# Dilated attention in head pairs, biased in PSUM, turned by the normaliser's diagonal, with part of each quad's chain behind the next quad's weight units

**Profiler page.** One profiled execution on the slowest core, in us unless ns is written; L12 is line 12 of the kernel. 1 busy time (PEld: TensorE's weight loads), 2 busy tenths in 40 slices (PEclk: granted clock), 3 DMA queues, 4 the chain that ended last, 5 costly groups with the idle time before them and its releaser, 6 DMA issues.

```text
span 3173.3 us, 43832 instructions
## 1 busy us (share of the span) xinstructions
PE 3013.8 (95%) x18740; PEld 2715.5 (86%) x18740; DVE 1782.6 (56%) x2592; ACT 1124.1 (35%) x1471; POOL 0.2 (0%) x4
## 2 busy tenths in 40 slices
PE   8987999998999989989999999899998999989898
PEld 8987998998999989978888877788887888875898
DVE  6666666665444476665555433655556555563654
ACT  4434444434333344432122323322223212244443
POOL 0000000000000000000000000000000000000000
PEclk9998999999888899999999975999999999998999
DMA  7653665666323256533433410244433444331453
GB/s 254 210 176 120 192 218 167 209 218 191 106 94 103 92 164 207 190 113 126 159 123 117 113 34 9 85 142 147 143 118 127 139 135 151 105 85 49 147 179 100
DMA packets 410167, 440.92 MB, mean 139 GB/s; under 512 B 20402, under 2 KB 371574, under 8 KB 409846
## 3 DMA queue, kind: packets, MB, share of 16 engines
q1 hardware_dynamic: 409830, 437.67, 43.3%
q10 hardware_dynamic: 144, 0.46, 0.0%
HBM read 433.11 MB, written 4.98 MB: 138 GB/s over the span
## 4 chain that ended last, share of the span: by engine, by line
PE 88%; DVE 6%; ACT 4%; issue 2%; DMA 0%; DVEq 0%; ACTq 0%; SPq 0%
PE bank L223 85%; PE bank L234 2%; ACT hi L745 1%; DVE lo L1248 1%; DVE x L1404 1%; DVE in_lo L1354 1%; ACT tmp L789 0%; ACT in_hi L779 0%; DVE tmp L1343 0%; DVE tmp L1382 0%; DVE soft L1656 0%; DVE stat L1328 0%; DVE stat L1330 0%; ACT stat L767 0%; ACT stat L769 0%
## 5 line engine op out<-in xcount | busy, mean ns | idle before, releaser
L223 PE MATMUL bank<-in_hi,hi 128*128 128x256 f32 (+1 forms) x3688 | 1184.9, 321 | 69.7 <-DVE in_lo L1354 37.4
L223 PE MATMUL bank<-in_lo,hi 128*128 128x256 f32 (+1 forms) x3688 | 1176.2, 319 | 0.0
L223 PE MATMUL bank<-in_hi,lo 128*128 128x256 f32 (+1 forms) x3688 | 1175.7, 319 | 0.0
L1248 DVE TENSOR_TENSOR lo<-raw,hi 128x2048 fp32r<-128x2048 f32 (+5 forms) x360 | 768.4, 2139 | 561.2 <-ACT hi L745 560.7
L745 ACT ACTIVATE hi<-raw 128x2048 fp32r<-128x2048 f32 (+5 forms) x360 | 642.7, 1788 | 672.5 <-PE bank L223 672.4
L223 PEld LDWEIGHTS bank<-in_hi,hi 128*128 128x128 f32 x3688 | 715.2, 194 | 123.6 <-DVE in_lo L1354 35.9
L223 PEld LDWEIGHTS bank<-in_lo,hi 128*128 128x128 f32 x3688 | 715.5, 194 | 44.0
L223 PEld LDWEIGHTS bank<-in_hi,lo 128*128 128x128 f32 x3688 | 714.7, 194 | 44.9
L223 PE MATMUL bank<-h_hi,hi 128*128 128x256 f32 (+1 forms) x1548 | 493.9, 319 | 11.5 <-DVE lo L1248 5.4
L223 PE MATMUL bank<-h_lo,hi 128*128 128x256 f32 (+1 forms) x1548 | 491.1, 317 | 0.0
L223 PE MATMUL bank<-h_hi,lo 128*128 128x256 f32 (+1 forms) x1548 | 490.9, 317 | 0.0
(11 more groups left out here) (139 smaller groups left out, 1902.3 us busy)
## 6 DMA issues: line engine op xcount, KB each, us to landing
raw<-in_ffn_w_gate SPq DMA_DIRECT2D x88, 1024.0 KB, 5.5
raw<-in_ffn_w_up SPq DMA_DIRECT2D x88, 1024.0 KB, 5.4
raw<-in_ada_w SPq DMA_DIRECT2D x72, 1024.0 KB, 5.1
raw<-in_ffn_w_down SPq DMA_DIRECT2D x61, 1024.0 KB, 5.4
raw<-in_attn_w_qkv SPq DMA_DIRECT2D x36, 1024.0 KB, 5.1
raw<-in_ffn_w_down SPq DMA_DIRECT2D x20, 768.0 KB, 4.6
raw<-in_ab_w_in SPq DMA_DIRECT2D x8, 1024.0 KB, 5.6
raw<-in_ffn_w_down SPq DMA_DIRECT2D x12, 512.0 KB, 3.5
```

Source lines behind the costliest of these rows:

```text
L223: done = self.q.e.matmul(out, lhs, rhs, start=start, stop=stop)
L1248: self.q.e.tensor_tensor(lo[:, 0:n], raw[:, 0:n], hi[:, 0:n].bitcast(F32), ALU.subtract).then_inc(*self.mark("lo_split", ("lo", j)))
```

**Timings so far.**

- time, median of 3: 3168.5 us (3167.59 to 3168.62)
- profiled execution: 3175.09 us, its span 3173.3 us
- mean granted clock of TensorE: 0.942
- PE busy: 3013.8 us, 95% of the span
- PE weight loads busy: 2715.5 us, 86%
- VectorE (DVE) busy: 1782.6 us, 56%
- ScalarE (ACT) busy: 1124.1 us, 35%
- chain that ended last: PE 88%, DVE 6%, ACT 4%, issue 2%
- HBM read: 433.11 MB, 138 GB/s over the span

**Task.**

```python
DIL_CONFIGS = ((128, 1), (512, 4), (2048, 16))     # window, dilation

def _alibi_slopes():
    n = N_DIL_GROUPS * N_HEADS                      # 48
    s = 2.0 ** (-8.0 * np.arange(1, n + 1) / n)
    return s.reshape(N_DIL_GROUPS, N_HEADS).astype(np.float32)

def _dilated_group(q, k, v, window, dilation, slopes):
    ...
    dist = (d * jnp.abs(rel)).astype(jnp.float32)
    bias = -slopes[:, None, None] * dist[None]
    scores = jnp.einsum('bdhnqe,bdhnke->bdhnqk', qs, kw) * (E ** -0.5) + bias[:, None]
    scores = jnp.where(valid, scores, MASK_VALUE)
    lse = jax.nn.logsumexp(scores, axis=-1)
    p = jnp.exp(scores - lse[..., None])
    o = jnp.einsum('bdhnqk,bdhnke->bdhnqe', p, vw)
    ...

def _dilated_attention_mixer(x, w_qkv, w_out):
    qkv = (x @ w_qkv).reshape(B, S, N_DIL_GROUPS, 3, N_HEADS, HEAD_DIM)
    ...                                             # o, lse of each group
    wts = jax.nn.softmax(jnp.stack(lses), axis=0)
    o = jnp.sum(wts[..., None] * jnp.stack(outs), axis=0)
    return o.reshape(B, S, ATTN_WIDTH).astype(x.dtype) @ w_out
```

**Patch.**

- An item is a pair of heads (j = 0, 1) and a tile of queries: 16 items in place of 32. The scores of the two heads use rows 0 to 63 and 64 to 127 of the array, issued in turn into two banks.
- The bias is one VectorE instruction over 512 columns, in place in PSUM, in place of three into SBUF (the distance tables of groups 1 and 2 are scaled beforehand). Peak and exponential read PSUM.
- The transposes are replaced by products with a diagonal matrix that holds the inverse of the softmax's sum, so that the turned weights are normalised.
- The values are computed as head dimension by queries, the two heads into the two halves of the array's columns, in one bank kept for it. The result is split into the projection's input directly; the rows' buffer and their transposes are gone.
- The work is issued by slots: one behind each weight unit, four without a unit behind each quad's ninth. A pair's scores are in slot 9, 10, 11 or 12 of its quad, its turning two slots later, its values three slots later. So two turnings and three value steps of a quad come behind the first three units of the next quad.

The core of the diff, of TensorE's (first), ScalarE's and VectorE's programs:

```diff
+class Attention:
...
+    def __init__(self, k, tag, items, begin, keys, bufs, groups):
+        self.tag, self.items, self.begin, self.keys, self.groups = tag, items, begin, keys, groups
+        self.weights, self.turned, self.k = bufs[0:4], bufs[4:8], k
+        self.slots = max(begin) + 4
+
+    def due(self, slot, after):
+        return [i for i, s in enumerate(self.begin) if s + after == slot]
+
+    def soft(self, i, j, what):
+        at = (2 * i + j) % 8
+        return self.k.m["soft"][:, what, at:at + 1]
+
+    def diagonal(self, i, j):
+        at = (2 * i + j) % 4
+        return self.k.m["exp"][:, at * P:(at + 1) * P]
+
+
 class Shared:
...
+    def dilated_attention(self):
+
+
+        items = [(hq, c, t) for hq in range(4) for c in range(2) for t in range(2)]
+        begin = [13 * hq + 9 + 2 * c + t for hq, c, t in items]
+        return Attention(self, "dil", items, begin, [512] * 16, [self.m["tmp"][:, i * 512:(i + 1) * 512] for i in range(8)],
+                         [(hq * 2 + c, t, 2) for hq, c, t in items])
 
     def na_buffers(self):
...
+
+        b = alone
+        if b is None:
+            b = self.ring.pop(0)
+            self.ring.append(b)
+        if not self.k.marks.wet:
+            self.k.use[key] = b
+        if b in self.user:
+            self.q.wait_ge(*self.at("free", self.user[b]))
+        self.user[b] = key
+        return self.m["banks"][b]
 
...
+    def attend_slot(self, att, slot, scores, values):
+        tag = att.tag
+        for i in att.due(slot, 0):
+            banks = [self.bank("scores", tag, i, j) for j in range(2)]
+            scores(att.items[i], banks, [("full", ("scores", tag, i, j)) for j in range(2)])
+        for i in att.due(slot, 2):
+            n_p = att.keys[i] // P
+            for j in range(2):
+                ps = self.bank("turned", tag, i, j)
+                self.q.wait_ge(*self.at("diagonal", tag, i, j))
+                for c in range(n_p):
+                    self.mm(ps[:, c * P:(c + 1) * P], att.weights[(2 * i + j) % 4][:, c * P:(c + 1) * P],
+                            att.diagonal(i, j), True, True,
+                            *([("full", ("turned", tag, i, j))] if c == n_p - 1 else ()))
+        for i in att.due(slot, 3):
+            group, place, places = att.groups[i]
+            if place == 0:
+                self.bank("attended", tag, group, alone=7)
+            self.q.wait_ge(*self.at("free", ("turned", tag, i, 0)))
+            self.q.wait_ge(*self.at("free", ("turned", tag, i, 1)))
+            events = [("values", tag, i)] + ([("full", ("attended", tag, group))] if place == places - 1 else [])
+            values(att.items[i], i, self.k.ps("attended", tag, group), place, events)
...
+        def scores(item, banks, events):
+            hq, c, t = item
+            qT, kT, _ = self.k.dilated_buffers(hq)
+            self.q.wait_ge(*self.at("free", ("v", "dil", hq, 2, 0, 1)))
+            for g, k0, n, col in ((0, 0, S, 0), (1, t * P, P, S), (2, t * P, P, S + P)):
+                for j in range(2):
+                    r = slice(j * HEAD, (j + 1) * HEAD)
+                    self.mm(banks[j][:, col:col + n], qT[r, g, c, t * P:(t + 1) * P], kT[r, g, c, k0:k0 + n],
+                            True, True, *([events[j]] if g == 2 else ()))
+
+        def values(item, i, out, place, events):
+            hq, c, t = item
+            v = self.k.dilated_buffers(hq)[2]
+            for n, (tile, g) in enumerate(((0, 0), (1, 0), (t, 1), (t, 2))):
+                for j in range(2):
+                    e = (2 * c + j) * HEAD
+                    self.mm(out[j * HEAD:(j + 1) * HEAD, place * P:(place + 1) * P], v[:, tile, g, e:e + HEAD],
+                            att.turned[(2 * i + j) % 4][:, n * P:(n + 1) * P], n == 0, n == 3,
+                            *(events if n == 3 and j == 1 else ()))
+
+        self.ring.remove(7)
+        slot = 0
...
         for hq in range(HEADS // 4):
             for g in range(DIL_GROUPS):
-                for which in range(2):
+                for which in range(3):
                     c0 = (g * 3 + which) * D + hq * quad
-                    self.project(("qk", hq, g, which), w_qkv[:, c0:c0 + quad], quad, x, S)
-                c0 = (g * 3 + 2) * D + hq * quad
-                self.value_rows(("dil", hq, g), w_qkv[:, c0:c0 + quad], x, 2)
-            qT, kT, v = self.k.dilated_buffers(hq)
-            self.q.wait_ge(*self.at("free", ("v", "dil", hq, 2, 0, 1)))
-
-            def scores(item, ps, event):
-                _, h, t = item
-                c, r, q0 = h // 2, (h % 2) * HEAD, t * P
-                for g, k0, n, col in ((0, 0, S, 0), (1, q0, P, S), (2, q0, P, S + P)):
-                    self.mm(ps[:, col:col + n], qT[r:r + HEAD, g, c, q0:q0 + P],
-                            kT[r:r + HEAD, g, c, k0:k0 + n], True, True, *([event] if g == 2 else ()))
-
-            def values(item):
-                _, h, t = item
-                e = slice(h * HEAD, (h + 1) * HEAD)
-                return [v[:, 0, 0, e], v[:, 1, 0, e], v[:, t, 1, e], v[:, t, 2, e]]
-
-            self.attend(("dil", hq), self.k.dilated_items(hq), scores, lambda item: 4, HEAD, values)
-        self.turn_rows("dil", 2, DC, (("dil", 3), 7))
-        self.project(("dil_out",), self.k.a["attn_w_out"][0], D, self.inputs("dil_rows", 0, S), S)
+                    if which < 2:
+                        self.project(("qk", hq, g, which), w_qkv[:, c0:c0 + quad], quad, x, S)
+                    else:
+                        self.value_rows(("dil", hq, g), w_qkv[:, c0:c0 + quad], x, 2)
+                    self.attend_slot(att, slot, scores, values)
+                    slot += 1
+            for _ in range(4):
+                self.attend_slot(att, slot, scores, values)
+                slot += 1
+        for slot in range(slot, att.slots):
+            self.attend_slot(att, slot, scores, values)
+        self.ring.append(7)
+        self.project(("dil_out",), self.k.a["attn_w_out"][0], D, self.inputs("dil_rows", S, S), S)
         self.mean("ln4", 0, self.mean_total("ln4"))
 
...
+    def attend_slot(self, att, slot, biased, scale, attended):
+        tag = att.tag
+        for i in att.due(slot, 1):
+            n = att.keys[i]
+            for j in range(2):
+                self.q.wait_ge(*self.at("neg_peak", tag, i, j))
+                self.free([("full", ("turned", tag, i - 2, j))] if i > 1 else self.tmp_free)
+                self.q.e.activation(att.weights[(2 * i + j) % 4][:, 0:n], self.k.ps("scores", tag, i, j)[:, 0:n],
+                                    ACT.Exp, bias=att.soft(i, j, 1), scale=scale,
+                                    accum_out=att.soft(i, j, 2)).then_inc(
+                    *self.mark("exp", ("exp", tag, i, j), ("free", ("scores", tag, i, j))))
+        for i in att.due(slot, 2):
+            n = att.keys[i]
+            for j in range(2):
+                self.q.wait_ge(*self.at("full", ("turned", tag, i, j)))
+                self.free([("values", tag, i - 2)] if i > 1 else self.tmp_free)
+                self.q.e.activation(att.turned[(2 * i + j) % 4][:, 0:n], self.k.ps("turned", tag, i, j)[:, 0:n],
+                                    ACT.Copy).then_inc(*self.mark("weights", ("free", ("turned", tag, i, j))))
+        for i in att.due(slot, 3):
+            group, place, places = att.groups[i]
+            if place == places - 1:
+                self.q.wait_ge(*self.at("full", ("attended", tag, group)))
+                attended(group)
+
...
+
+        def attended(chunk):
+            self.q.e.activation(self.m["in_hi"][:, chunk, tok], self.k.ps("attended", "dil", chunk)[:, 0:S],
+                                ACT.Copy).then_inc(*self.mark("in_hi", ("in_hi", "dil_rows", chunk, 1)))
+
...
                     self.project(quad, keep)
+                    self.attend_slot(att, slot, True, 1.0, attended)
+                    slot += 1
...
+    def attend_slot(self, att, slot, bias, scale, attended):
+        tag = att.tag
+        for i in att.due(slot, 0):
+            n = att.keys[i]
+            for j in range(2):
+                ps = self.k.ps("scores", tag, i, j)
+                self.q.wait_ge(*self.at("full", ("scores", tag, i, j)))
+                if bias:
+                    bias(att.items[i], j, ps, ("biased", tag, i, j))
+                    self.q.wait_ge(*self.at("biased", tag, i, j))
+                self.q.e.tensor_reduce(att.soft(i, j, 0), ps[:, 0:n], AX_X, ALU.max).then_inc(
+                    *self.mark("peak", ("peak", tag, i, j)))
+                self.q.wait_ge(*self.at("peak", tag, i, j))
+                self.q.e.tensor_scalar(att.soft(i, j, 1), att.soft(i, j, 0), -scale, None, ALU.mult).then_inc(
+                    *self.mark("neg_peak", ("neg_peak", tag, i, j)))
+        for i in att.due(slot, 1):
+            for j in range(2):
+                self.q.wait_ge(*self.at("exp", tag, i, j))
```

(114 more changed lines are left out.)

**After the run.** The kernel now needs 1.6% less time.

| | before | after |
|---|---|---|
| time, median | 3168.56 us (3167.59 to 3174.53) | 3117.48 us (3114.95 to 3124.51) |
| ratio after to before | | 0.9838, 95% interval 0.9818 to 0.9859 |
| span of the profiled execution | 3173.3 us | 3113.2 us |
| mean granted clock of TensorE | 0.942 | 0.959 |
| stretch from the first scores to the output projection | 793.40 to 1096.30: 302.9 us | 792.20 to 1044.19: 252.0 us |

The stretch that the change touches became 50.9 us shorter. The spans differ by 60 us. The other 9 us lie in code that the change left alone, 7 of them late: from the last product with the latents, ahead of the last attention mixer, to the end it is 307 us in one profile and 300 in the other.

The account below looks back on a forecast made before the run. The kernel was taken as TensorE-bound, with VectorE pacing the attention left before the units. New attention at 102 us against 139 saved 37, less 3 for the clock gave 34: 3134 us, within 3118 to 3151.

Parts of the forecast that it names:

- Three quads cost 24 us each: Dilated attention after: each quad that has weight units behind it costs 24 us, its TensorE work behind units included.
- The last costs about 30 us: Last quad's dilated attention after: about 30 us, as it has no weight units to hide behind.
- The blocks and the turning of the rows take 139 us before: Kernel before: four dilated attention blocks between weight units, with the last one's row turning, take about 139 us together.
- I take off 3 us for the clock: Last step of the sum: 3 us taken off the 37 saved for the clock, giving 34.
- bubble: Each old attention block is a bubble in a TensorE-bound kernel: 34.4 us at 0.64 of TensorE's clock.
- 0.12 us a pass: Price of TensorE passes in the new blocks, from 44 us / 368; eight make a head's diagonal products about 1 us.
- Later pairs' latency hides behind weight units: Dilated attention after: later pairs' latency is hidden behind weight units, but their TensorE work, 6.8 to 9 us a quad, is not.
- The strongest way to the other side: Low clock lasts three weight units behind each of three quads: 52 us, ending about 3186 us; slower overall got 0.04.

**Why the prediction was wrong.**

The forecast was 3134 us, a gain of 34; measured were 3117.5 us, a gain of 51. The main cause of the measured gain is TensorE's clock. Before, it fell to half in each of the four attention blocks and stayed there for 27 to 31 us, into the next weight units; after, it is low for 3 to 7 us a block. Of the stretch from the first scores to the output projection, some 120 us ran at half clock before and 20 us after. If TensorE had work in all of that time, half of the difference, about 50 us, is what this is worth; an estimate from above, near enough, since some of it fell into waits.

What it is worth at least was measured on one and the same code, the kernel before with full products in place of transposes: a block took 25.65 us at full clock and 38.57 us with the clock fallen. Four such blocks at full clock are 3 x 25.65 + 28.01 = 105 us, a bound from above for the old order, since they held added products. Attention before cost 145 us (the stretch of 302.9 us less 27 units of 5.85 us), so the low clock cost the old order at least 40 us. The 20 us at half clock that are left after can cost the new order up to 10. So the clock is some 30 to 50 of the 50.9 us, and at most 21 us are less work and less waiting. A second run agrees: the kernel before with only the shape of the values' product changed, which costs the same at full clock, was 31 us shorter in the stretch.

Point by point:

- "Three quads cost 24 us each": right. They cost 23.3 us on average; the first cost 23.5: 16.2 ahead of the units (forecast 15 to 17) and 7.3 behind them (6.8 to 9).
- "The last costs about 30 us": too high by 6. It took 24.1; the wait that units were thought to hide was 0.6 us long there, since VectorE had already worked ahead.
- "The blocks and the turning of the rows take 139 us before": right (139.7), but the slow weight units behind three of them were left out. Nine units took 54.4 us there and 52.65 where the clock was full at their start: 5.3 us in three places.
- "I take off 3 us for the clock": this is the step that failed. The clock was entered as a cost of the new order, and the forecast had it nowhere as what the old order loses, though it read 0.64 beside the block's 34.4 us. Nothing more came off: the 23.5 and 24.1 us of the new blocks hold what the low clock still costs. On the other side it gave back 5.3 us in the weight units behind the old blocks. And what was booked as a bubble was half-speed work: TensorE was busy all through 22 us of the first block, at 0.50.
- The terms of the miss: 34 forecast, 3 from this, 5.3 from the slow units, 5.9 from the last block, 2.7 from small ones (three quads, and 139.7 for 139): 50.9.
- That the sum came as near as 34 has some luck in it. It set old blocks measured mostly at half clock against new ones priced at full clock (0.12 us a pass). That the new blocks would have that clock was not argued.
- "Later pairs' latency hides behind weight units": true and worth nothing. With all attention ahead of the units the stretch was 251.9 us, with it behind them 252.0. A reader who takes the change by its title, work put behind weight units, would credit the wrong part.
- The strongest way to the other side, a low clock that lasts three units into the next stretch, did not come. The clock was back before the first unit behind every block of the kernel after.

Which part of the change gives the clock back? No single one. In the old order, either of two changed products was enough to gain more than half: values streamed as 128 columns (31 us of the stretch, alone), or full products in place of transposes (27 us, though they add TensorE work). In the new order both could be taken away (with the normaliser left out) and the stretch was even 3 us shorter. Only with the two heads' scores in turn as well did the clock stay low for 13 us and more a block, and the stretch grow by 16 us. Even then, with every product in the form of the kernel before, 37.6 of the 50.9 us were kept; that kernel also leaves out the turning of the rows, so this is not the clock alone. What in the new order helps beyond the form of the products stays open: pairs, the single wait at the start and the bias in PSUM were not separated.

Alternating the two heads, in place of one behind the other, is worth 9.0 us of the stretch. The Trainium skill ("TensorE: Matmul & The Clock Gate", Part 3 on packing small matmuls) says that products in distinct row groups or column groups run concurrently. The traces agree: the eight passes of one head's values took 1.09 us, and the sixteen of two heads, alternated, 1.09 us as well. With one head behind the other the sixteen took 1.58 us, so they overlapped in part even so.

**What to carry to other kernels.**

Read the granted clock beside every stretch before pricing it, and price both sides at the clock that each will have: a block at 0.61 is not a bubble to be hidden but work that may go much faster as it stands (25.65 us in place of 38.57 for the same code). When small products follow a short wait, try another form of them (more columns a load, both halves of the array at once) even where it adds work: here a pure addition of TensorE work gained 23 us, by three blocks of four. Check what interleaving brings by undoing it alone; here it brought nothing.

**What the runs showed of the hardware.**

- In the kernel before the clock stayed at 0.50 for 22 us while TensorE's records were gapless (scores on 64 rows, transposes, products of 64 columns behind loads of 128 x 128), and came back 4 us into dense weight units. The Trainium skill ("TensorE: Matmul & The Clock Gate", Part 1) says that the gate goes by how busy the engine has recently been. The falls agree with it: each came in a wait of 1.2 to 4.9 us or at most 2.1 us behind one. But a busy share of 100% in the records was not enough to bring the clock back. With the values in the other shape it came back inside three blocks and never fell in the fourth; with the old forms in the new order it came back 12 to 15 us after the wait. So the form of the products counts, and it is not all.
- The same sequence of instructions can fall or not: with full products in place of transposes, the clock stayed at 1.00 in blocks one, two and four and fell in the third, at 953 us, in a wait of 1.24 us that every block has. No row shows what differed.
- A bias of 512 columns read and written in place in PSUM took 0.69 us, less than three pieces into SBUF (0.81 us), and a peak read from PSUM took the same 0.69 us as one read from SBUF.
